# Projection and forgetting attention in one block, dead buffers handed over singly

**Profile.** The page is one execution under the profiler, slowest core; times in us unless marked ns, Lnnn a source line. Parts: engine busy times, 40 slices in busy tenths (PEclk is TensorE's granted clock), DMA queues, the critical chain, the costliest instruction groups (busy, mean ns, idle before and its releaser), DMA issues. The chain is left out here.

```text
span 709.8 us, 10960 instructions; the slowest of 8 cores (704.8 to 709.8 us)
## 1 busy us (share of the span) xinstructions
PE 669.2 (94%) x4254; PEld 582.0 (82%) x4254; DVE 500.4 (70%) x843; ACT 323.6 (46%) x502; POOL 96.2 (14%) x72
## 2 busy tenths in 40 slices
PE   4998899999999998599999999999999999999995
PEld 4986889989899897488888876766888999888994
DVE  4668989999897788566667658767756655555554
ACT  5565233743743544446333433523455544455443
POOL 2224112322322135030000000100000000000001
PEclk9999999999999999689999999999999999999998
DMA  7883423325423303935454130001837666666521
GB/s 184 240 234 111 102 64 90 94 76 139 94 72 96 136 16 107 186 71 120 110 132 91 31 122 28 0 1 35 279 131 225 219 181 191 193 185 196 186 89 60
DMA packets 69291, 87.25 MB, mean 123 GB/s; under 512 B 37268, under 2 KB 55524, under 8 KB 68068
## 3 DMA queue, kind: packets, MB, share of 16 engines
q1 hardware_dynamic: 69240, 86.55, 43.9%
HBM read 72.77 MB, written 13.79 MB: 122 GB/s over the span
## 5 line engine op out<-in xcount | busy, mean ns | idle before, releaser
L669 PE MATMUL psum<-k_work_hi,p_w_hi 128*128 128x256 f32 (+1 forms) x408 | 117.7, 288 | 1.0 <-DVE p_w_lo L466 1.0
L669 PE MATMUL psum<-k_work_hi,p_w_lo 128*128 128x256 f32 (+1 forms) x408 | 114.5, 281 | 0.0
L669 PE MATMUL psum<-k_work_lo,p_w_hi 128*128 128x256 f32 (+1 forms) x408 | 114.5, 281 | 0.0
L1647 DVE TENSOR_TENSOR c_w_lo<-k_w_raw,c_w_hi 128x1024 fp32r<-128x1024 f32 x48 | 58.6, 1222 | 32.3 <-ACT c_w_hi L1567 32.1
L669 PEld LDWEIGHTS psum<-k_work_hi,p_w_hi 128*128 128x128 f32 (+1 forms) x408 | 74.0, 181 | 3.4 <-DVE p_w_lo L466 2.7
L669 PEld LDWEIGHTS psum<-k_work_lo,p_w_hi 128*128 128x128 f32 (+1 forms) x408 | 74.1, 182 | 0.6
L669 PEld LDWEIGHTS psum<-k_work_hi,p_w_lo 128*128 128x128 f32 (+1 forms) x408 | 74.1, 182 | 0.0
L1075 DVE CUSTOM_DVE_ANT_0 f_scratch<-psum,f_max_masks 128x512 f32<-128x512 f32 x64 | 43.5, 692 | 20.1 <-PE psum L1153 9.7
L669 PE MATMUL psum<-p_w_hi,k_work_hi 128*128 128x512 f32 x128 | 51.5, 403 | 0.5 <-DVE p_var L484 0.5
L1567 ACT ACTIVATE c_w_hi<-k_w_raw 128x1024 fp32r<-128x1024 f32 x48 | 49.2, 1048 | 4.9 <-PEq L1293 3.1
L669 PE MATMUL psum<-p_w_hi,k_work_lo 128*128 128x512 f32 x128 | 51.1, 399 | 0.0
(11 more groups left out here) (260 smaller groups left out, 1862.1 us busy)
## 6 DMA issues: line engine op xcount, KB each, us to landing
k_w_raw<-w_ff SPq DMA_DIRECT2D x64, 512.0 KB, 4.4
k_work_raw<-x_t SPq DMA_DIRECT2D x32, 256.0 KB, 4.6
feat<-p_w_raw SPq DMA_DIRECT2D x32, 256.0 KB, 3.1
p_w_raw<-w_kv SPq DMA_DIRECT2D x8, 612.0 KB, 6.1
f_ka<-feat SPq DMA_DIRECT2D x8, 512.0 KB
f_kb<-feat SPq DMA_DIRECT2D x8, 512.0 KB, 6.7
f_v<-v_dram SPq DMA_DIRECT2D x8, 512.0 KB, 5.3
k_w_raw<-w_o SPq DMA_DIRECT2D x8, 512.0 KB, 8.5
```

Source lines behind the costliest of these rows:

```text
L669: op = nc.tensor.matmul(out, w[i], a[j], start=start and k == 0, stop=stop and k == 2, skip_group_check=shared)
L1647: nc.vector.tensor_tensor(w_lo[i % RING], raw[:, i % RAW, :], w_hi[i % RING].bitcast(F32), ALU.subtract).then_inc(w_ready, 1)
```

**Starting point.**

| what | value |
|---|---|
| median of 3 runs | 712.41 us (711.7 to 712.66) |
| the profiled execution's own time | 711.63 us |
| its span on the slowest core | 709.8 us (the cores: 704.8 to 709.8) |
| PE busy | 669.2 us (94%) |
| DVE busy | 500.4 us (70%) |
| ACT busy | 323.6 us (46%) |
| POOL busy | 96.2 us (14%) |
| DMA | 87.25 MB, mean 123 GB/s |

**Task.**

```python
h = rmsnorm(x, g_mix)                          # x: (2048, 1024) float32
p = h @ w_in                                   # all projections in one
fq, fk, fv, f_logit, q_lat, kv_lat, k_rope_raw = split(p)
# group A, forgetting attention: 8 heads x 64, causal
logcum = cumsum(log_sigmoid(f_logit + b_f))
o_fox = softmax(fq @ fk.T / 8 + logcum[q] - logcum[k] + causal) @ fv
# group B, latent attention: 8 heads, low-rank queries and keys, rotary part
cq  = rmsnorm(q_lat, g_q) @ w_q_up
ckv = rmsnorm(kv_lat, g_kv) @ w_kv_up
o_mla = softmax(q_mla @ k_mla.T / sqrt(96) + chunk_mask) @ v_mla
x = x + concat(o_fox, o_mla) @ w_o
x = x + relu(rmsnorm(x, g_mlp) @ w_ff1)**2 @ w_ff2
out = rmsnorm(x, g_final)
```

**Patch.** Both functions now fill one block, and there is no border between them. The buffers of `fox` lie in buffers of `project` (keys and queries in the split key weights, values in the rest of the value weights, exponentials in the sums), each used once its last reader is done, by a wait of its own. For this the value columns of the weights move to buffers of their own, so that a weight tile is split by two instructions each on ACT and DVE in place of one. The norm of the last token block moves ahead of the last latent norm of the block before it; the last half of the last values moves from the middle of the last block to the end of the projection, behind all query products, and the six maxima chunks of head 0 stand between its eight steps. Splits of head 0's queries move from DVE to ACT and POOL.

```diff
-                        dst, width = w_hi[:, i - KC, :], W_KV
+                nc.scalar.activation(wv[i - KC][0], w_raw[i % RAW][:, W_KEYS:W_KV], ACT.Identity,
+                                     scale=gains[:, i - KC:i - KC + 1])
+                dst, width = wk_hi[:, i - KC, :], W_KEYS
...
-                        hi, lo, width = w_hi[:, i - KC, :], w_lo[:, i - KC, :], W_KV
+                hi, lo, width = wk_hi[:, c, :], wk_lo[:, c, :], W_KEYS
+                nc.vector.scalar_tensor_tensor(wv[c][1], w_raw[i % RAW][:, W_KEYS:W_KV], gains[:, c:c + 1],
+                                               wv[c][0].bitcast(F32), ALU.mult, ALU.subtract)
...
+            if n + 1 == LAST:
+                norm_tokens(LAST)
                     variance(("lat", n))
                     inverse(("lat", n), lat_n[:, :])
                     norm_latent(n)
-                n = BLOCKS - 1
-                gate_sums(n)
+        gate_sums(LAST - 1)
+        read_latent(LAST)
+        rotary_key(LAST)
+        read_keys(LAST, 0)
+        gate_sums(LAST)
+        read_keys(LAST, 1)
+        variance(("lat", LAST))
+        inverse(("lat", LAST), lat_n[:, :])
+        norm_latent(LAST)
...
-                    for t in range(2):
+            for t in range(1 if n == LAST else 2):
                         pe.wait_ge(v_read, 2 * (n - 2) + t + 1)
                         for c in range(KC):
                             last = v_part(n, t, c)
...
+        sp.wait_ge(p.k_done, 2 * LAST)
+        sp.dma_start(qa_all[ROW_M:ROWS].bitcast(F32), by_chunk(fixed[0:ROWS - ROW_M, :])).then_inc(minus_landed, 16)
+        load_one(0)
+        sp.wait_ge(p.k_stored[0], 32 * LAST)
+        for i in range(2):
+            sp.wait_ge(p.gate_stored[i], 16 * LAST)
+        load_keys(0)
+        load_low_keys(0)
...
+        sp.wait_ge(p.v_done, 2 * LAST)
...
+        load_even_values(0, slice(0, FRONT), v_front_landed)
+        load_keys(1)
...
-                split_queries(0)
-                low_absorbed(0)
                 for x in before:
                     if x == ("max", 0, 2):
-                        dve.wait_ge(masks_landed, 16)
+                dve.wait_ge(masks_landed[0], 16)
                     read(x)
-                low_absorbed(1)
-                rotary_rest(0)
+        for g in range(2):
+            low_absorbed(g)
...
-                absorb_heads(range(HEADS))
-                for x in before:
-                    score_chunk(x)
+        maxima, row = before[:-1], before[-1]
+        pe.wait_ge(p.v_read, 2 * (LAST - 1))
+        for c in range(KC):
+            last = p.value_part(LAST, 1, c)
+            if c == KC - 1:
+                last.then_inc(p.v_done, 1)
+            k = c - (KC - len(maxima))
+            if k == 0:
+                pe.wait_ge(p.lm_read, LAST)
+                pe.wait_ge(p.var_done, p.lat_summed)
+            if k >= 0:
+                score_chunk(maxima[k])
+        pe.wait_ge(p.nq_ready, 2)
+        pe.wait_ge(p.absorb_split, 1)
+        absorb_heads(range(GROUP))
+        score_chunk(row)
+        pe.wait_ge(p.v_read, 2 * LAST)
+        pe.wait_ge(p.rope_in, 2)
+        absorb_heads(range(GROUP, HEADS))
...
-        project(nc, io, keep, feat, v_dram, aug, fixed)
...
+        with ExitStack() as ctx, nc.Block() as block:
+            projected = project(nc, ctx, block, io, keep, feat, v_dram, aug, fixed)
+            fox(nc, ctx, block, io, keep, projected, feat, v_dram, aug, fixed)
```

More of the change, by code:

```diff
@@ L16 @@
 from contextlib import ExitStack
+from dataclasses import dataclass
+from typing import Any
 import numpy as np
@@ L49 @@
 GATE0 = 2 * ROPE
-COL_K, COL_V, COL_LAT, COL_MISC = 0, W_HEADS, 2 * W_HEADS, 2 * W_HEADS + KV_LORA
-W_KV = COL_MISC + MISC
+COL_K, COL_LAT, COL_MISC = 0, W_HEADS, W_HEADS + KV_LORA
+W_KEYS = COL_MISC + MISC
+W_KV = W_KEYS + W_HEADS
 W_Q = W_HEADS + Q_LORA
@@ new lines @@
+@dataclass
+class Projected:
+    wk_hi: Any
+    wk_lo: Any
+    value_rest: Any
+    sums_home: Any
+    fox_max_mask: Any
+    lat_max_mask: Any
+    scratch: Any
+    nq: Any
+    absorb: Any
+    value_part: Any
+    lm_done: Any
+    lm_read: Any
+    k_done: Any
+    k_low: Any
+    k_stored: Any
+    v_done: Any
+    v_read: Any
+    v_stored: Any
+    gate_done: Any
+    gate_stored: Any
+    lat_sums_done: Any
+    lat_summed: int
+    var_done: Any
+    rope_in: Any
+    rope_added: Any
+    plain_done: Any
+    nq_ready: Any
+    absorb_split: Any
+    absorb_high: Any
+    absorb_landed: Any
+    plain_high: Any
+    values: Any
+    store_values: Any
+    plain_ps: Any
+    q_sums_done: Any
+    by_halves: Any
+    rope_raw: Any
+    square: Any
+    k_stage: Any
@@ L1859, in program @@
     v_dram = nc.dram_tensor("v_dram", [HEADS, P, KT, HD], F32).ap()
-    fixed = nc.dram_tensor("fixed", [3, SEQ], F32).ap()
+    fixed = nc.dram_tensor("fixed", [4, SEQ], F32).ap()
     aug = nc.dram_tensor("aug", [HEADS, 2, SEQ], F32).ap()
@@ L1883, in program @@
         hold("trig_q", [2 * ROPE, OWN], F32)
-        project(nc, io, keep, feat, v_dram, aug, fixed)
-        hold("qabs_hi", [P, HEADS, OWN], F32R)
-        hold("qabs_lo", [P, HEADS, OWN], F32R)
+        hold("value_hi", [P, KC * W_HEADS], F32R)
         hold("qr", [P, HEADS, OWN], F32R)
         hold("latt", [P, KT, P], F32)
-        fox(nc, io, keep, feat, v_dram, aug, fixed)
+        for i, name in enumerate(("qabs_hi", "qabs_lo")):
+            keep[name] = keep["value_hi"][:, cols(i, HEADS * OWN)].rearrange("p (h n) -> p h n", h=HEADS)
+        with ExitStack() as ctx, nc.Block() as block:
+            projected = project(nc, ctx, block, io, keep, feat, v_dram, aug, fixed)
+            fox(nc, ctx, block, io, keep, projected, feat, v_dram, aug, fixed)
         hold("o_hi", [P, KC, OWN], F32R)
@@ L1935, in shape_constants @@
         "ident": np.eye(P, dtype=np.float32),
-        "fixed_rows": np.repeat(np.float32([[-1], [-1], [1]]), SEQ, axis=1),
+        "fixed_rows": np.repeat(np.float32([[0], [-1], [-1], [1]]), SEQ, axis=1),
         "ident_b": np.eye(P).astype(bf16),
@@ L1952 @@
     kr0 = lat0 + Q_LORA + KV_LORA
-    kv_cols = np.concatenate([np.arange(W_HEADS, 3 * W_HEADS), lat0 + Q_LORA + np.arange(KV_LORA), swapped(kr0),
-                              gate0 + np.arange(HEADS)])
+    kv_cols = np.concatenate([np.arange(W_HEADS, 2 * W_HEADS), lat0 + Q_LORA + np.arange(KV_LORA), swapped(kr0),
+                              gate0 + np.arange(HEADS), np.arange(2 * W_HEADS, 3 * W_HEADS)])
     q_cols = np.concatenate([np.arange(W_HEADS), lat0 + np.arange(Q_LORA)])
```

2013 lines of the change are left out of this document (1048 added, 965 removed).

**After the run.** Faster: a run takes 0.81% less time than it did.

The changed kernel takes 706.89 us (median of 4 runs, 705.33 to 708.43) against 712.52 us for the kernel before in the same runs: a ratio of 0.9919 with a 95% interval of 0.9900 to 0.9938, that is 5.6 us less. Forecast were 698.0 us, 14.4 us less. The profiled execution took 706.51 us, with a span of 704.7 us on the slowest core (697.9 to 704.7 us over the cores).

What follows compares the result with a forecast made beforehand. The prediction took TensorE to bound the kernel on both sides of the border, idling at it. Its terms, 12.4 + 4 - 2 = 14.4 us less, gave 698.0 us, with a range of 693.5 to 704.0.

Steps and rivals of the forecast that it cites:

- TensorE bounds both sides of the border: Between first and second block: TensorE is the bound on both sides and idles there for block end, loads and maxima.
- the block's end and the late loads: TensorE's idle time at the border, 1.7 us for the block's end and 5.8 us for loads, leaves the path.
- VectorE then ends last: At the border VectorE is what ends last, coming to head 0's maxima at about 278 us.
- the first term: At the border: head 0's scores start near 283.5 us in place of 295.9, a gain of 12.4 us.
- 5.5 us from there: VectorE at head 0's maxima: six reads at 0.69 us, two small reductions, transpose and copy need about 5.5 us.
- the estimate of 278 us: VectorE comes to head 0's maxima at about 278 us, its gate sums and last norm done in earlier idle time.
- The second term: Scores behind the border, 11 us mostly at clock 0.50: shrink by up to 5 us if it stays up; 4 counted.
- the falling clock as a rival: Behind the border: if the granted clock falls as before, about 9 us of gain remain; no chance given.
- The cost terms: Against the gain: about 1 us for doubled weight splits at the start, 1 us for head 1's late-loaded keys.
- The prediction's mechanism for a slower kernel: Maxima between value products: late keys or VectorE hold these up; with the doubled splits 714 us; chance of slower 0.04.

**Why the prediction was wrong.**

The prediction said that TensorE bounds both sides of the border and idles at it, that the change takes the block's end and the late loads off the path, and that VectorE then ends last. All three hold up to head 0's scores. TensorE's waits of 5.8 us for loads and 1.7 us for the block's end are gone, and its longest wait after the change, 3.2 us, is for VectorE. The direction was right, and the size was off: 5.6 us gained where 14.4 were forecast.

The main cause: the change moved 5.5 us of value products behind the query products, into the gap ahead of head 0's scores, and the gap did not become shorter. From the end of the query products to head 0's first scores it is 15.9 us before and 15.6 us after (median over the cores), because VectorE's own queue now fills it. VectorE ended its projection work, and came to the maxima, at about 281.0 us, where it had ended that work at 279.7 us before (medians), although the query products now ended almost 5 us earlier. Cutting VectorE's rotation of the latent queries from 0.69 to 0.17 us an instruction, with all else unchanged but GpSimd's additions behind it, brought the gap down to 10.9 us and the times to 703.5 and 705.2 us, where the changed kernel took 707.1 to 710.2 us on the same chip. The medians add up to the gain: 5.5 us of values moved, 0.3 us of gap and 0.5 us of what follows up to the latent maxima, less about 0.8 us by which the query products end late, make 5.5 us; the median span fell by 5.2 us and the kernel's time by 5.6 us.

The step that failed is the first term, 12.4 us for head 0's scores starting at 283.5 us in place of 295.9. It rested on VectorE coming to the maxima at about 278 us and needing 5.5 us from there. On the slowest core it came at 280.9 us and wrote the row at 288.7 us, 7.8 us later, and the scores started at 289.0 us. That is a gain of 7.0 us on this core (296.0 to 289.0). In the median over the cores it is 5.1 us (293.48 to 288.34 us): the term was also read from one core, whose border was the longest of the eight.

Why VectorE came late: the estimate of 278 us, with gate sums and last norm put into earlier idle time, had nothing in it for VectorE being held up. In the changed kernel one VectorE instruction with 256 columns took 3.23 us in place of 0.41, beside a GpSimd instruction of 4.61 us, and another 1.90 us in place of 0.42, beside one of 2.40 us; the second is work that the change moved from VectorE to GpSimd to relieve it. With these two GpSimd instructions cut to 16 columns, VectorE came to the maxima 3.4 us earlier on every core (4.2 us behind the query products in place of 7.6), ending its projection work at 278.5 us in the median, and the kernel took 702.8 to 705.2 us. So the estimate would have come out nearly right without this. The Trainium skill says in "SBUF — State Buffer", section "Who interferes with whom", that a VectorE instruction with two inputs in SBUF contends with a GpSimd instruction that reads SBUF, and that one with at most one SBUF input, outside some copying modes, does not. The trace agrees with both: the two that were held up have both inputs in SBUF, and instructions with one input in PSUM took their 0.42 us beside the same GpSimd instruction.

The reads took longer than estimated (7.8 us for 5.5): each maxima chunk stood behind a step of the values, and both ran at a granted clock of 0.65 from 282 to 284 us and of 0.50 from 284 to 286 us, behind the 3.2 us in which TensorE waited for VectorE's first read. With extra matmuls in that hole the clock stayed at 1.00 and the scores came about 1.5 us earlier behind the query products. The runs in which VectorE came early had no such hole and kept 1.00 there too, so their 4.7 to 4.9 us contain this.

The second term, 4 us for a clock that stays up behind the border, failed as well. From head 0's scores to the latent maxima it took 13.6 us before and 13.1 us after, so the term gave 0.5 us. The clock fell again while head 0's scores ran, on all eight cores and ahead of the wait for head 1's keys; on the slowest core it was still at 0.50 at 300 us. One core of the changed kernel, in a later execution, kept 1.00 from 275 to 315 us. There the same stretch took 10.5 us, so about 2.6 us more of this term were there to be had, and its span was 4.3 us below the median of its execution. That is what single cores show; no run kept the clock up on all cores without delaying the work behind it. The prediction named the falling clock as a rival at about 9 us of gain (its own sum without the 4 us gives 10.4), and the measured gain lies below even that, because the first term fell short too.

The cost terms, 1 us for the doubled weight splits and 1 us for head 1's keys, are not contradicted, but no run shows the first. The query products end about 0.8 us later than 5.5 us ahead of their old place (273.3 against 272.5 us), and this mark lies between 273.0 and 274.2 us in runs that change nothing ahead of it; the doubled splits were not taken away. The keys cost 2.7 us on the slowest core, but loading them about 12 us earlier, into another dead buffer, took no time off the kernel by itself (706.7 and 707.6 us): TensorE's wait for them was there on three of eight cores only. With VectorE's rotation short as well it counted, 1.5 us in the median span (699.5 to 698.0 us), with two executions of each.

The prediction's mechanism for a slower kernel, late keys or a late VectorE holding up the values between which the maxima stand, did happen: the last value step came at 285.7 us in place of about 279. It cost little: with all maxima behind the values, these ended 6 us earlier, and head 1's chunk started at 294.0 us against 293.8, with a granted clock of 0.50 on most cores.

What stays open: what a clock at 1.00 through the whole border would be worth on every core; and how much of the remaining gap of 10.7 us the 2.10 us that VectorE waits for ScalarE's root, and ScalarE's work between the row and the second unit's scores, make up. None of these was taken away alone.

**What to carry to other kernels.**

Filling a hole on the busiest engine with work from ahead of it gains that work's time only, until the queue of the engine that ends the hole is shortened as well; so the chain of that second engine must be summed from the end of its last input, on the new order, not from the old trace's idle time. Work handed to GpSimd to relieve VectorE can hold up a VectorE instruction with both inputs in SBUF until it ends (3.23 us in place of 0.41 here). And a border's length should be taken as a median over the cores: on the slowest core of the kernel before, the gap ahead of head 0's scores was 16.6 us, the longest of the eight, against 15.9 us in the median.

**What the runs showed of the hardware that was not expected.**

A VectorE instruction of 32 x 256 elements with both inputs in SBUF took 3.23 us beside a GpSimd subtraction of 4.61 us and ended 0.28 us after it; the same one took 0.41 us with GpSimd's cut short. A cast of 8 x 256 elements took 1.13 us beside another GpSimd instruction, in place of 0.27. And 14 matmuls whose result nobody reads, in a hole of 3.2 us, kept the granted clock at 1.00 ahead of head 0's scores on all eight cores; without them it fell to 0.50 there on six of eight. With all maxima moved behind the values, head 1's chunk came 6.0 us behind head 0's scores on the six cores whose clock was at 0.50, and 3.6 us behind them on a core at 1.00.
